# Moving two of four weight block sums from VectorE to GpSimd in a two-layer transformer trunk

**Profiler page.** The page is one execution under the profiler, slowest core; times in us unless marked ns, Lnnn a source line. Parts: engine busy times, 40 slices in busy tenths (PEclk is TensorE's granted clock), DMA queues, the critical chain, the costliest instruction groups (busy, mean ns, idle before and its releaser), DMA issues.

```text
span 2089.5 us, 29937 instructions
## 1 busy us (share of the span) xinstructions
PE 2078.7 (99%) x10866; PEld 1777.8 (85%) x10866; DVE 1420.5 (68%) x1692; ACT 1048.8 (50%) x1353; POOL 0.7 (0%) x5
## 2 busy tenths in 40 slices
PE   9999999999999999999999999999999999999999
PEld 8888888888888888888888877888888888888887
DVE  5655565566766666779885677566666666678884
ACT  6545554544444444455554666554444444445453
POOL 0000000000000000000000000000000000000000
PEclk9999999999999999999999999999999999999999
DMA  7665555656556555566666544665655565656665
GB/s 250 212 178 170 167 176 175 185 171 201 176 187 200 190 179 192 184 190 218 200 200 189 180 143 132 181 186 177 198 176 188 188 193 182 200 180 209 203 206 169
DMA packets 206266, 390.69 MB, mean 187 GB/s; under 512 B 12860, under 2 KB 17772, under 8 KB 206188
## 3 DMA queue, kind: packets, MB, share of 16 engines
q1 hardware_dynamic: 203884, 387.45, 59.5%
q10 hardware_dynamic: 2304, 2.20, 0.3%
HBM read 387.48 MB, written 2.11 MB: 186 GB/s over the span
## 4 chain that ended last, share of the span: by engine, by line
PE 93%; DVE 3%; DMA 1%; ACT 1%; issue 1%; DVEq 0%; ACTq 0%
PE ps L1310 38%; PE ps L1300 31%; PE ps L1306 16%; PE ps L1325 2%; PE ps L1327 2%; PE ps L1326 2%; DMA raw<-in_ffn_w_down 1%; DVE wlo L955 1%; PE ps L1448 1%; PE ps L1505 0%; PE ps L1516 0%; PE ps L1532 0%; DVE xf L1038 0%; PE ps L1549 0%; PE ps L1556 0%
## 5 line engine op out<-in xcount | busy, mean ns | idle before, releaser
L1300 PE MATMUL ps<-hs,whi 128*128 128x512 f32 x2832 | 663.6, 390 | 0.0
L1300 PEld LDWEIGHTS ps<-hs,whi 128*128 128x128 f32 x2832 | 524.6, 188 | 104.4
L999 DVE TENSOR_TENSOR wlo<-raw,whi 128x1024 fp32r<-128x1024 f32 x352 | 414.7, 1221 | 288.0 <-PE ps L1306 189.1
L955 DVE TENSOR_TENSOR wlo<-raw,whi 128x1024 fp32r<-128x1024 f32 x352 | 427.2, 1223 | 256.7 <-ACT whi L669 255.5
L669 ACT ACTIVATE whi<-raw 128x1024 fp32r<-128x1024 f32 x354 | 374.0, 1060 | 389.3 <-PE ps L1310 334.3
L676 ACT ACTIVATE whi<-raw 128x1024 fp32r<-128x1024 f32 x352 | 366.0, 1056 | 264.6 <-DMA raw<-in_ffn_w_up 198.3
L1306 PEld LDWEIGHTS ps<-hs,wlo 128*128 128x128 f32 x2816 | 352.6, 191 | 8.7
L1306 PE MATMUL ps<-hs,wlo 128*128 128x256 f32 x2816 | 355.3, 283 | 0.0
L1310 PE MATMUL ps<-whi,hs 128*128 128x512 f32 x1088 | 275.2, 395 | 0.7 <-ACT whi L669 0.7
L1310 PE MATMUL ps<-whi,gs 128*128 128x512 f32 x1024 | 253.7, 389 | 0.0
L1310 PEld LDWEIGHTS ps<-whi,hs 128*128 128x128 f32 x1088 | 201.2, 188 | 41.7 <-DVE hs L1021 0.9
(11 more groups left out here) (194 smaller groups left out, 1389.5 us busy)
## 6 DMA issues: line engine op xcount, KB each, us to landing
raw<-in_ffn_w_up SPq DMA_DIRECT2D x352, 512.0 KB, 4.4
raw<-in_ffn_w_down SPq DMA_DIRECT2D x176, 512.0 KB, 4.6
raw<-in_fox_w_in SPq DMA_DIRECT2D x98, 512.0 KB, 3.9
raw<-in_swa_w_in SPq DMA_DIRECT2D x40, 512.0 KB, 3.7
raw<-in_fox_w_out SPq DMA_DIRECT2D x32, 512.0 KB, 4.4
raw<-in_swa_w_out SPq DMA_DIRECT2D x32, 512.0 KB, 4.2
xk<-in_x SPq DMA_DIRECT2D x8, 256.0 KB, 5.8
out_x<-xk SPq DMA_DIRECT2D x8, 256.0 KB, 4.8
```

Source lines behind the costliest of these rows:

```text
L955: tt(wlo[slot][:, :], raw[slot][:, :], whi[slot][:, :].bitcast(F32), ALU.subtract).then_inc(lo_ready, 1)
L999: tt(wlo[slot][:, :], raw[slot][:, :], whi[slot][:, :].bitcast(F32), ALU.subtract).then_inc(lo_ready, 1)
L1300: return pe.matmul(ps[:, bank, :], whi[slot][:, c:c + P], moving.rearrange("p h t -> p (h t)"), start=first, stop=last)
```

**Starting point.**

| quantity | before |
|---|---|
| median of 3 runs | 2089.69 us (2089.46 to 2091.65) |
| profiled execution: its own time, its span | 2091.24 us, 2089.5 us |
| TensorE matmul busy | 2078.7 us, 99% |
| VectorE busy | 1420.5 us, 68% |
| ScalarE busy | 1048.8 us, 50% |
| GpSimd busy | 0.7 us |
| granted TensorE clock | 1.00 |
| HBM traffic over the span | 186 GB/s |

**Reference program.**

```python
def conv_glu_ffn(h, w_up, conv_w, conv_b, w_down):
    gu = h @ w_up
    gate, up = jnp.split(gu, 2, axis=-1)
    gate = causal_depthwise_conv(gate, conv_w, conv_b)
    return (jax.nn.silu(gate) * up) @ w_down

def reference(x, ...):
    for i in range(DEPTH):
        h = rms_norm(x, attn_norm[i])
        x = x + (fox_mixer if i % 2 == 0 else swa_mixer)(h, ...)
        h = rms_norm(x, ffn_norm[i])
        x = x + conv_glu_ffn(h, ffn_w_up[i], ffn_conv_w[i], ffn_conv_b[i], ffn_w_down[i])
    return x
```

**Modification.** GpSimd makes the first two of a pair's four sums, b11+b12 and b12+b22. It starts a pair when both units have landed, the pair before has its `tlo`, and (at the start of a run) the result of the run before has been taken out of `tsum`. VectorE waits for both sums, then makes the other two from the first. ScalarE waits for the sums of both engines.

```diff
 (scalar, conv_hi, kind "t")
-                    act.wait_ge(v_t, 4 * m + 4)
+                    act.wait_ge(p_t, 2 * m + 2)
+                    act.wait_ge(v_t, 2 * m + 2)
...
 (gpsimd)
+            def sums(layer):
+                for i, (kind, c, k) in enumerate(DOWN_ORDER):
+                    if kind != "s":
+                        continue
+                    u = U_FFN[layer] + 16 * UP_GROUPS + i
+                    m = seven_no(layer, c, k)
+                    first, second = raw[u % RAW], raw[(u + 1) % RAW]
+                    b11, b12, b22 = first[:, 0:512], second[:, 0:512], second[:, 512:1024]
+                    pool.wait_ge(w_land[u % RAW], 16 * (u // RAW + 1))
+                    pool.wait_ge(w_land[(u + 1) % RAW], 16 * ((u + 1) // RAW + 1))
+                    pool.wait_ge(v_xs, layer + 1)
+                    if m:
+                        pool.wait_ge(v_tl, m)
+                        pool.wait_ge(v_e, 7 * (m // SEVEN))
+                    pool.tensor_tensor(tsum[:, 0, :], b11, b12, ALU.add).then_inc(p_t, 1)
+                    pool.tensor_tensor(tsum[:, 1, :], b12, b22, ALU.add).then_inc(p_t, 1)
+
+            sums(0)
             pool.wait_ge(unit_done, U_SWA)
             pool.memset(prs[:, :, 0:2, CHUNK:P], 0.0).then_inc(g_zero, 1)
+            sums(1)
...
 (vector, seven_sums)
-                tt(tsum[:, 0, :], b11, b12, ALU.add).then_inc(v_t, 1)
-                tt(tsum[:, 1, :], b12, b22, ALU.add).then_inc(v_t, 1)
-                dve.wait_ge(v_t, 4 * m + 1)
+                dve.wait_ge(p_t, 2 * m + 2)
                 tt(tsum[:, 2, :], tsum[:, 0, :], b22, ALU.add).then_inc(v_t, 1)
-                dve.wait_ge(v_t, 4 * m + 3)
+                dve.wait_ge(v_t, 2 * m + 1)
                 tt(tsum[:, 3, :], tsum[:, 2, :], b21, ALU.add).then_inc(v_t, 1)
```

More of the change, by code:

```diff
@@ L357, in trunk @@
         v_t = sem("v_t")
+        p_t = sem("p_t")
         a_th = sem("a_th")
@@ L959, in seven_sums @@
                 first, second = raw[u % RAW], raw[(u + 1) % RAW]
-                b11, b21 = first[:, 0:512], first[:, 512:1024]
-                b12, b22 = second[:, 0:512], second[:, 512:1024]
+                b21, b22 = first[:, 512:1024], second[:, 512:1024]
                 dve.wait_ge(w_land[u % RAW], 16 * (u // RAW + 1))
```

**Estimate beforehand.** It took TensorE to bound the down stages, with a pair's buffer loop at 10.7 us passing TensorE's 10.2 us. Losses of 5.6 us a layer, 11 in all, somewhat less for earlier loads, gave 2099 us, range 2091.5 to 2108.

**After the run.** Run time went up by 0.61%.

The kernel with the change takes 2103.2 us (median of 4 runs, 2102.78 to 2103.8) against 2090.55 us before, measured beside it: a ratio of 1.0061, 95% interval 1.0048 to 1.0075. It is slower by 12.65 us. The profiled execution took 2102.78 us, with a span of 2100.8 us.

The account below looks back on a forecast made before the run.

Parts of the forecast that it names:

- a loop that would pass TensorE's rhythm: Ring of pair buffers in the down stages: 10.7 us a turn against TensorE's 10.2 us, losing some 0.5 us per pair.
- VectorE's saved time is worth nothing: Down stages: TensorE waits for rounded sums only twice, 1.6 us in all; a faster VectorE could give back no more.
- A GpSimd sum takes 1.1 us: GpSimd's two sums in series per pair: estimated 1.1 us each, 2.3 us for both, plus 0.2 us of hand-over.
- A load lands 5.1 us after its buffer is free: Pair's loads: from the remainders' end at 946.64 to the next sums at 951.75 was taken as 5.1 us.
- the forecast of 10.7 us: One turn of the pair loop: loads 5.1 us, GpSimd 2.5 us, VectorE's last two sums and remainders 3.1 us.
- The forecast's sum: Loss over both layers: 5.6 us a layer, 11 in all, somewhat less if loads land earlier than 5.1 us.
- The first pair of a layer comes 1.3 us later: First pair of each layer: with no lead to hide the delay, it comes 1.3 us later.
- Some 5.6 us a layer: Each layer: first pair 1.3 us, five more 2.5 us, second run about 1.8 us beyond a lead of about 2 us.
- The engines might hold each other up: Slow rival, chance 0.1: where GpSimd and VectorE both read two operands, one 1.2 us operation for each of 24 pairs, up to 2120 us.
- The strongest way to the other side: Loads land well before 5.1 us, GpSimd works during VectorE's plain remainders, only each layer's first pair pays: about 2092 us.

**Why the prediction was right.**

The forecast was 2099 us, some 9 us slower, by a loop that would pass TensorE's rhythm; the time was 2103.2 us, slower by 12.65 us or 0.61%. The main cause of the loss is that loop, and runs on the chip show it. A pair is two units of weights, and its block sums need both. Its weights can only be loaded when VectorE has made the remainders of the pair before, which lies in the same buffers. With the change one turn runs: load 4.6 to 4.8 us, two GpSimd sums with hand-over 2.8 us, two VectorE sums and two remainders 3.1 us; 10.77 us in a steady stretch of the trace, against 10.20 us that TensorE needs for a pair and two plain units. When VectorE kept all four sums and merely waited for three GpSimd memsets at the same place, the loop was 10.70 us in such a stretch and the kernel took 2102.65 us, the same loss without one GpSimd sum. With one sum on GpSimd and one on VectorE at the same time the loop was 9.94 us on average, and the kernel took 2091.73 us, not measurably more than before.

Point by point:

- *VectorE's saved time is worth nothing* held, as far as the runs go. Its busy time fell by 31 us, and it idled 70.2 us waiting for GpSimd. TensorE had waited for the pairs' sums twice in the whole span, 1.6 us in all, and no run came out faster than the kernel before.
- *A GpSimd sum takes 1.1 us* was too little: a pair's first sum took 1.28 to 1.41 us in 23 of 24 pairs, and the two together 2.58 us at the median. The Trainium skill (GPSIMD Engine Reference, "Performance versus the Vector engine") gives 4497 ns for 2048 columns; scaled to 512 that is an estimate of 1.12 us, too low by 0.17 us.
- *A load lands 5.1 us after its buffer is free* was too much for most turns: the chain shows 4.6 to 4.8 us in the steady stretch, though 5.2 and 5.5 us in single turns. The 5.1 us also held time in which VectorE was still at work on other units. That the loop came out so near the forecast of 10.7 us is partly luck, since the two errors cancelled: 10.82 us on average in the first run of six pairs, and 10.58 to 11.47 us, 10.89 on average, over all 20 turns. The forecast's sum came to 11 us and was then lowered for early loads; the longer sums ate that up.
- *The first pair of a layer comes 1.3 us later* was off: in the first layer it came 0.36 us later, since its load took 5.83 us in that execution against 6.93 us (GpSimd's first sum began at 931.79, VectorE's had begun at 932.96); in the second layer it added 0.19 us, again behind a shorter load (5.68 us against 6.38). Why these loads were shorter stays open. In the first layer the second pair made up for it, 1.48 us behind, after a turn of 11.17 us.
- *Some 5.6 us a layer* held: TensorE's lag behind the kernel before was 5.46 us after the first layer and 11.30 us after the second. In the second run of six of each layer the lead that VectorE had gained over TensorE (units made ready before their turn) hid the delay of the first pairs: in the first layer TensorE's start on the rounded sums went from 1023.09 to 1026.50 us, and two pairs later from 1043.49 to 1046.90, the same 3.4 us.
- *The engines might hold each other up* stood as a rival with a chance of 0.1. The effect exists (a VectorE sum of 0.69 us took 1.78 us when it ran beside one of GpSimd), but costs the change next to nothing, because VectorE is idle while GpSimd works: of 48 GpSimd sums one was plainly stretched, 2.12 us in place of 1.29, beginning at 1980.93 while a VectorE remainder ran from 1980.68; the lead at the start of that run hid it (TensorE's lag went from 8.98 to 9.09 us).

The strongest way to the other side was that loads land so early that GpSimd works while VectorE still makes plain remainders. It did not come about: in the steady stretch VectorE's plain remainders end at 964.48 us, and GpSimd's first sum, released by the load, begins at 964.52. The two come close, though: for one pair the sum began at 953.68 us, 0.25 us before such remainders ended, and took 1.41 us in place of 1.29.

**What to carry to other kernels.**

Work that is moved off an engine which is not the limit is judged by the loop that it stands in: add up, for one buffer, the load and every step up to the release that lets the next load start, and compare with the rhythm of the engine that bounds the stage. A slower engine in series can push that loop past the threshold though every engine has time to spare; here 1.5 us more in the loop (2.8 us from the landing to a pair's third sum in place of 1.3) crossed it by 0.6 us, and the 24 pairs paid 11.3 us. And GpSimd beside VectorE is no second VectorE where both read two operands from SBUF: count their times one after the other.

**What the runs showed of the hardware.**

A GpSimd sum of two 128 x 512 float32 operands took 1.29 us where VectorE takes 0.69 us, and a GpSimd memset of the same size 0.53 us. When a VectorE sum began 0.05 us after a GpSimd sum, it took 1.78 us, some 0.5 us past the other's end; when a VectorE remainder of 1.22 us and two GpSimd sums of 1.29 us were started over one another, they took 2.31, 2.13 and 2.27 us. In the latter case GpSimd's first sum ended at 978.82 us, the remainder at 979.90 and GpSimd's second sum at 981.05, one after the other: the two engines did such operations one at a time. The Trainium skill (SBUF — State Buffer, "Who interferes with whom") says that a VectorE instruction with two SBUF inputs contends with a GpSimd instruction that reads SBUF; these traces agree. That spoiled two repairs. With a remainder of VectorE put beside GpSimd's sums the kernel took 2119.19 us, slower than with the change alone; with two GpSimd sums put beside three of VectorE it took 2107.3 us, which cannot be told from the change with certainty but is no better.
